# Moving the spread of the keys' root ahead of the odd convolution slot in the preparation of an RWKV-7 layer

### Which function is being tuned?

```python
conv_out = jax.nn.silu(c) @ p["w_o_conv"]                  # 8 convolution slots, one per 128 columns
...
w_log = -jax.nn.softplus(-(p["w0"] + jnp.tanh(wd) @ p["w_up"])) - 0.5   # low rank, first half
decay = jnp.exp(-jnp.exp(w_log))
a = jax.nn.sigmoid(p["a0"] + ad @ p["a_up"])               # low rank, second half
kk = (k * p["k_k"]).reshape(hs)
kk = kk / jnp.maximum(jnp.sqrt(jnp.sum(kk * kk, -1, keepdims=True)), 1e-12)   # the keys' root
kf = k * (1.0 + (a - 1.0) * p["k_a"])
y, new_wkv = _wkv7(r, decay, kf, v, kk, a, state)
bonus = jnp.sum(r * kf * p["r_k"], -1, keepdims=True) * v
...
merged = gates[..., :D_MODEL] * conv_out + gates[..., D_MODEL:] * rwkv_out
```

### Which lines change?

The spread becomes a function. It is called for tile 0 ahead of the loop, and for tile j+1 right after the low rank of tile j+1, so that it comes before the odd convolution slot of tile j in TensorE's program order. Waits, operands and counts stay as they are.

```diff
             low_rank(0)
-            for j in range(DT):
+            def root_spread(j):
+
                 cols = slice(P * j, P * j + P)
                 pe.wait_ge(S["tz_ready"], 3 * j + 1)
                 if j == 0:
                     pe.wait_ge(S["rn_ready"], 2)
                 for h in range(2):
                     last = nc.tensor.matmul(cut(ps[0], h), erow[:, cols], rn[:, h * HALF:(h + 1) * HALF], start=True, stop=True)
                 last.then_inc(S["rnb_ready"], 1)
+
+            root_spread(0)
+            for j in range(DT):
                 if j:
                     pe.wait_ge(S["prep_dve"], 9 * (j - 1) + 5)
                     head_sum(j - 1, p_rk, S["bonus_used"])
                 if j < 4:
                     conv_slot(2 * j)
                 if j + 1 < DT:
                     low_rank(j + 1)
+                    root_spread(j + 1)
                 if j < 4:
                     conv_slot(2 * j + 1)
```

### What did one profiled run look like?

How to read it: one execution, slowest core, us unless ns; L and a number is a source line. 1 busy time by engine, 2 the same in 40 slices (tenths; PEclk the granted TensorE clock), 3 DMA queues, 4 the chain that set the end, 5 groups by cost and what they waited for, 6 DMA issues and landing times.

```text
span 1646.0 us, 34536 instructions
## 1 busy us (share of the span) xinstructions
PE 1517.0 (92%) x14022; PEld 1418.6 (86%) x14022; DVE 855.2 (52%) x1208; ACT 473.7 (29%) x728; POOL 489.2 (30%) x305
## 2 busy tenths in 40 slices
PE   6999999999965999988899999779999999999995
PEld 5999998889734999864899899349999999999995
DVE  5499999744887765348257620337422122211247
ACT  4222222244551223312221433322333122212221
POOL 3455442023000000002454022016444334433441
PEclk9999999999977999986899999889999999999997
DMA  4122227113401110241232443342212222222221
GB/s 155 67 74 77 76 81 94 65 68 126 137 11 14 20 15 18 55 169 42 77 141 102 143 139 147 145 190 74 73 68 76 76 77 76 67 82 69 76 89 77
DMA packets 75852, 141.08 MB, mean 86 GB/s; under 512 B 43328, under 2 KB 46016, under 8 KB 73712
## 3 DMA queue, kind: packets, MB, share of 16 engines
q1 hardware_dynamic: 71760, 134.30, 25.8%
q0 software_dynamic: 1280, 5.24, 0.8%
q10 hardware_dynamic: 2720, 0.20, 0.1%
HBM read 124.76 MB, written 12.99 MB: 84 GB/s over the span
## 4 chain that ended last, share of the span: by engine, by line
PE 32%; issue 20%; POOL 9%; DVE 7%; ACT 2%; DMA 1%; POOLq 0%; DVEq 0%; ACTq 0%; SPq 0%; PEldq 0%
PE ps L416 16%; PE ps L521 12%; POOL wlo L394 7%; POOL hdl L1960 2%; PE ps L2173 1%; DMA kc<-in_kc 1%; DVE ar L1716 1%; DVE wlo L349 1%; PE ps L2096 1%; PE ps L1998 1%; PE ps L2182 1%; ACT whi L343 0%; ACT pex L1415 0%; PE ps L2200 0%; DVE ht L1866 0%
## 5 line engine op out<-in xcount | busy, mean ns | idle before, releaser
L394 POOL TENSOR_TENSOR wlo<-raw,whi 128x1024 fp32r<-128x1024 f32 x142 | 361.2, 2544 | 551.4 <-ACT whi L383 551.1
L383 ACT ACTIVATE whi<-raw 128x1024 fp32r<-128x1024 f32 x150 | 158.3, 1055 | 269.8 <-PE ps L416 253.9
L416 PE MATMUL ps<-fnl,whi 128*128 128x320 f32 x704 | 160.8, 309 | 0.0
L416 PE MATMUL ps<-fnh,whi 128*128 128x320 f32 x704 | 160.4, 309 | 0.0
L416 PE MATMUL ps<-fnh,wlo 128*128 128x320 f32 x704 | 160.4, 309 | 0.0
L416 PE MATMUL ps<-xnl,whi 128*128 128x320 f32 x672 | 155.4, 313 | 3.7 <-POOL wlo L394 3.7
L416 PE MATMUL ps<-xnh,whi 128*128 128x320 f32 x672 | 153.9, 310 | 0.0
L416 PE MATMUL ps<-xnh,wlo 128*128 128x320 f32 x672 | 153.8, 310 | 0.0
L416 PEld LDWEIGHTS ps<-xnl,whi 128*128 128x128 f32 x672 | 113.1, 189 | 6.6 <-POOL wlo L394 3.9
L416 PEld LDWEIGHTS ps<-fnl,whi 128*128 128x128 f32 x704 | 117.7, 188 | 0.3
L416 PEld LDWEIGHTS ps<-fnh,whi 128*128 128x128 f32 x704 | 117.7, 188 | 0.0
(11 more groups left out here) (336 smaller groups left out, 3237.8 us busy)
## 6 DMA issues: line engine op xcount, KB each, us to landing
raw<-in_slots SPq DMA_DIRECT2D x174, 512.0 KB, 3.3
kc<-in_kc SPq DMA_DIRECT2D x4, 2048.0 KB, 8.5
vc<-in_vc SPq DMA_DIRECT2D x8, 1024.0 KB, 9.1
xin<-in_x SPq DMA_DIRECT2D x4, 640.0 KB, 7.6
tmp_g<-tmp POOLq DMA_DIRECT2D x8, 320.0 KB, 2.5
tmp_m<-pr POOLq DMA_DIRECT2D x8, 320.0 KB, 3.6
m1t<-tmp_m SPq DMA_DIRECT2D x1, 2560.0 KB, 12.2
t2t<-tmp_g SPq DMA_DIRECT2D x1, 2560.0 KB, 18.2
```

Source lines behind the costliest of these rows:

```text
L383: nc.scalar.activation(whi[s][:].rearrange("p a b -> p (a b)"), raw[s][:], ACT.Copy).then_inc(S["w_hi"], 1)
L394: on.tensor_tensor(wlo[s][:].rearrange("p a b -> p (a b)"), raw[s][:], whi[s][:].rearrange("p a b -> p (a b)").bitcast(F32), ALU.subtract) ...
L416: last = nc.tensor.matmul(cut(ps[s], h, n), a[:, k, :], b[:, k, h * w:(h + 1) * w], start=(k == 0 and q == 0), stop=(k == k_tiles - 1 and ...
```

### How long did it take before?

| what | value |
|---|---|
| time, median of 3 runs (lowest to highest) | 1645.48 us (1644.29 to 1647.18) |
| profiled execution: own time / span | 1647.7 us / 1646.0 us |
| TensorE matmul busy, whole span | 1517.0 us (92%) |
| VectorE busy, whole span | 855.2 us (52%) |
| ScalarE busy, whole span | 473.7 us (29%) |
| mean granted TensorE clock | 0.954 |
| first and last spread (L2072) | start at 406.9 us and 479.1 us |

### What was expected?

TensorE was taken to set the pace in tiles 0 to 3 and VectorE behind the last slot; three turns' 0.8 us, less about 0.4 from the first, gave about 0.5 us later: 1646.0 us, range 1644.3 to 1647.9 us.

### Did it help?

The kernel needs nearly the same time, 0.3% more.

The kernel became slower: 1653.15 us (median of 13 runs, 1647.81 to 1655.81) against 1646.81 us for the kernel before on the same chip (13 runs, 1644.29 to 1653.11). The ratio that was estimated from all the runs is 1.003, with a 95% interval of 1.0018 to 1.0042, that is 3 to 7 us (the two medians by themselves are 6.3 us apart). The profiled execution took 1653.15 us, with a span of 1651.5 us against 1646.0 us.

The account below looks back on a forecast made before the run.

Parts of the forecast that it names:

- The sum without the clock: Tiles 0 to 3, TensorE's reordered work: three turns add 0.8 us, the first gives back about 0.4; about 0.5 us later.
- 2.14 us more from the low rank to the end of the odd slot: TensorE, each turn: the spread and the wait for the tanh lengthen this part from 5.00 to 7.14 us.
- 1.88 us less from there to the next even slot: TensorE, each turn: of 3.13 us only the head sum, 1.25 us, is left, with the gating beside it.
- what the first and the last turn give back: Ends of tiles 0 to 3: first about 0.4 us; last about 2.1 us, as spread and p_kk no longer precede the gating.
- a turn: Tiles 0 to 3, paced by TensorE: about 11.8 us before, growing by about 0.26 us.
- The wait for the tanh: TensorE ahead of the spread, until the tanh empties ps0: 0.87 us, taken from where a spread already followed its low rank.
- VectorE's wait ahead of p_kk: VectorE in tiles 0 to 3: its 1.24 us idle, with the spread behind the odd slot, would be freed.
- the delay went on to the recurrence: Behind the last slot VectorE alone bounds, 9.90 of 10 us busy, so it passes on the about 0.5 us.
- A falling clock: Six convolution slots: clock falls to 0.66, some 2 us more each, about 1658 us; strongest way to slower (chance 0.09).
- the extra idling: TensorE's added idle time, claimed to lower the granted clock to 0.66 here, as it does behind the slots.

### Why was the prediction wrong?

The prediction was 1646.0 us in a range of 1644.3 to 1647.9 us, no measurable change, with 0.85 for that: 0.5 us more than before. The kernel took 1653.15 us, 6.3 us more than the kernel before in the same series, and became 0.3% slower (interval 0.18 to 0.42%).

**The main cause.** The change put the low rank (matmuls of 64 rows) and the spread (16 rows) next to each other, with a wait of 0.87 us between them, and in the profiled execution TensorE's granted clock then fell to 0.50 at the start of three of the four odd convolution slots. These took 5.17, 5.22 and 5.25 us in place of 3.72 us, 4.48 us in all, out of the 5.05 us by which the preparation grew (from the first p_kk to the last operation of tile 7 on VectorE: 81.14 against 76.09 us). With the wait filled by matmuls of 128 rows, in the same order, the odd slots of those tiles took 3.71 us (that of tile 0, ahead of which TensorE then idled 1.87 us, took 5.40 us). The fall is not one execution's: the 13 runs of the kernel after have a mean granted clock of 0.949 in the median (0.947 to 0.953), the kernel before has 0.954 in its profiled execution and 0.955 in the median of each of two later series of 31 and 18 runs (0.951 to 0.957). This mean covers a whole execution and does not tell where in it the clock fell.

**The order of the work: right.** The sum without the clock was 0.5 us: 2.14 us more from the low rank to the end of the odd slot, 1.88 us less from there to the next even slot, and what the first and the last turn give back. The 5.05 us less the 4.48 us of slow matmuls leave 0.57 us, and where the clock held, with the wait filled, a turn (from one even slot to the next) took 12.09 us against 11.82 us, 0.27 us more where 0.26 was forecast. The wait for the tanh was 0.87 us as forecast, VectorE's wait ahead of p_kk vanished as forecast, and behind the last slot the delay went on to the recurrence, which started 4.07 us later (491.45 against 487.38 us; the preparation had started 1.0 us earlier). Some 1 us more was lost in the recurrence (239.7 against 238.7 us), which the sum did not have either.

**The clock: the step that failed.** The sum took each slot at its duration of before, about 3.7 us, so that the clock's term stood at nothing; it measured 4.48 us. A falling clock was only named as the way to slower, within a chance of 0.09. Its reason was too narrow and its price too high: it blamed the extra idling, and it let six slots run slowly for 2 us more each, where three did for 1.5 us more each. With the wait alone added to the kernel before, and the spread left behind the slot, the profile shows the same idle 0.87 us and no slow slot, and the mean clock of its runs stayed at 0.955. With matmuls of 16 rows in the place of the wait, for 1.44 us, TensorE was busy 3.89 of 3.89 us and the clock fell all the same, in two of three slots; with as many matmuls of 128 rows it fell in none of the three (1648.67 and 1645.19 us, against 1643.75 us). With three such matmuls in place of six the two kernels took 1649.76 and 1646.87 us, against 1644.71 us. So in these runs a stretch of matmuls with few rows sufficed, without idling; that idling adds to it in the kernel after is not excluded, nor is it shown that the rows and not the values of the added matmuls made the difference.

The Trainium skill, in "TensorE: Matmul & The Clock Gate", section "The HAM clock gate (the "warmup" mystery)", says that the clock gate follows how busy the engine has been recently, and gives the lower level to an engine that idled. For the case of few rows this trace goes beyond it: an engine without a gap lost its clock, and the measurement decides.

**What the trace had shown.** At its first slot the kernel before already ran low rank, spread and slot one behind the other, and the pairs of that slot are 0.53 us apart at first and 0.29 us later. TensorE was busy 3.92 of the 4.00 us ahead of it (404 to 408 us, clock 1.00), and the clock was 0.59 over the next 3 us: a fall without the idling that the prediction blamed. The change repeats that sequence four times. The warning lay in the trace, and the prediction does not mention it.

**What stays open.** Not every execution meets the fall at the same slots: the first slot, ahead of which none of the kernels changes anything, was slow (5.2 to 5.3 us) in five of eight profiled executions and ran at 3.7 us in three. With matmuls of 16 rows just filling the wait, one execution of 1645.23 us shows no slow odd slot while the median was 1649.76 us. A profile shows one execution, so how many slots fall on average is not known. The page "TensorE: Matmul & The Clock Gate" of the Trainium skill says, in the section "The HAM clock gate (the "warmup" mystery)", that the number of matmuls at the lower level when a kernel starts differs from run to run of the same kernel; the first slot here, 404 us into the kernel, differs between executions too.

**Moving the spread without the cost.** With the spread in the middle of the odd slot, where the tanh is long done, TensorE did not wait and no odd slot was slow; the preparation shrank to 74.07 us. The time, 1643.80 us against 1644.71 us (ratio 0.9984 to 1.0004), shows no clear gain; the recurrence behind it took 1.5 us longer than before (240.2 against 238.7 us).

### What carries over to other kernels?

Before matmuls with few rows are moved next to each other, look for a place in the trace where that sequence already stands, and at the granted clock and the spacing of the full matmuls right behind it. A dependent small matmul can be placed in the middle of a full slot instead, whose matmuls cover the wait and keep the few-row work apart. When a wait is taken from one engine, follow what that engine waits for next: here p_kk, the VectorE operation that reads the spread, was freed of 1.24 us, and the gating behind it then waited 2.91 us for the slot that had been pushed back and slowed.

### What did the runs show of the hardware that was not expected?

TensorE's clock can fall while it is fully busy: 3.89 of 3.89 us busy on matmuls of 64 and 16 rows, and then a mean granted clock of 0.57 over the next 2.62 us, with full matmuls in pairs 0.53 us apart in place of 0.29 us. The same stretch with 128-row matmuls in its middle left the clock at 1.00. Also, the recurrence took 238.7 us from its first matmul to the first averaging over heads in the profile of before, and 239.7 us in that of after, where the clock was still 0.50 over 470 to 486 us (0.61 before). All eight profiled executions split in the same way: in four (the kernel before, the wait alone, and three added matmuls of 16 or of 128 rows) the last spread, some 9 us ahead of the recurrence, ran in 1.34 us, and the recurrence took 238.3 to 238.7 us; in the other four (the kernel after, the spread in the middle of the slot, and six added matmuls of 16 or of 128 rows) that spread took 2.5 us, half the clock, and the recurrence 239.7 to 240.2 us. That a lower clock ahead of the recurrence costs it some 1.5 us is thus likely, but nothing was changed to test it.
